# Block substitution of a gated delta rule moved into the projection's last tiles, and the loop's gate differences moved to GpSimd

### What is the reference?

```python
def gated_delta_chunked(q, k, v, beta, g, s0):
    incl, strict = tri_masks()
    q, k, v, beta, g = map(to_chunks, (q, k, v, beta, g))
    gc = jnp.cumsum(g, axis=-1)
    decay = jnp.exp(jnp.where(incl, gc[..., :, None] - gc[..., None, :], -jnp.inf))
    kk = jnp.einsum("nbhid,nbhjd->nbhij", k, k)
    a_mat = jnp.where(strict, beta[..., :, None] * kk * decay, 0.0) + jnp.eye(CHUNK, dtype=kk.dtype)
    rhs = jnp.concatenate([v * beta[..., None], k * (beta * jnp.exp(gc))[..., None]], axis=-1)
    sol = lax.linalg.triangular_solve(a_mat, rhs, left_side=True, lower=True, unit_diagonal=True)
    ...
    qk = jnp.einsum("nbhid,nbhjd->nbhij", q, k) * decay
    def step(s, xs):
        qd, kd, u_c, w_c, qk_c, al = xs
        v_new = u_c - jnp.einsum("bhck,bhkv->bhcv", w_c, s)
        o = jnp.einsum("bhck,bhkv->bhcv", qd, s) + jnp.einsum("bhij,bhjv->bhiv", qk_c, v_new)
        s = s * al[..., None, None] + jnp.einsum("bhck,bhcv->bhkv", kd, v_new)
        return s, o
```

### Which lines change?

- The twelve Key products move from tiles 11 to 14 to tiles 9 to 12, and the gates' running sums from tile 12 to tile 11, with the copies and stores behind them; ScalarE's queue now stores the Key products. Context projections alternate between two PSUM banks, and Key products between two others.
- The 16x16 blocks of a Key product are loaded once for both directions: half of the partitions now hold another chunk, not the other direction. The decays of the two directions lie side by side in the free dimension.
- A masked addition ahead of the exponential replaces a minimum ahead of it and a masking multiplication behind it.
- The 15 substitution steps are spread over nine places in tiles 13, 14 and 15.
- Two of the twelve stores of the inverses are issued at the end of the projection; the other ten follow the first loads of the core.
- In the core loop GpSimd computes the gate differences (`gate`), with an addition of a large negative number in place of the minimum. ScalarE's `decays` and first `differences` of the next pair move later.

```diff
+    def store_start(self, eng, c, u):
+        w, q = c % 2, c // 2
+        src = self.start_blocks[u][64 * w:64 * w + 64, q]
+        eng.dma_start(self.dram(self.start_dram, (2 * c + u) * CHUNK_AT, [BLOCK_AT, 64], [P, BLK], [1, BLK]), src).then_inc(
+            self.sem(f"start_stored{c if u == 0 else [1, 0, 5, 4, 3, 2].index(c)}"), 16)
...
-        grams_at = {(11, 1): [0], (12, 1): [1, 2, 3], (13, 0): [4, 5, 6], (13, 1): [7, 8, 9], (14, 0): [10, 11]}
+        grams_at = {(9, 1): [0], (10, 0): [1, 2], (10, 1): [3, 4], (11, 0): [5, 6], (11, 1): [7, 8], (12, 0): [9, 10], (12, 1): [11]}
...
-                    if (i, n) == (12, 0):
+                    if (i, n) == (11, 1):
                         gates()
...
-                def start_blocks(dve):
-                    a, x, one = square16(near), square16(start), lambda v, n, m: v.to_broadcast([P, 6, n, m])
-                    dve.wait_ge(near_in, 16 * 12)
-                    dve.wait_ge(decays_done, 1)
-                    dve.wait_ge(unit_made, 2)
-                    self.dve.after(dve, dve.tensor_tensor(near, near, decays, ALU.mult))
-                    for s in range(BLK - 1):
+                def substitute(dve, begin, end):
+                    a, x, one = square16(decays, 6), square16(start, 6), lambda v, n, m: v.to_broadcast([P, 6, n, m])
+                    if begin == 0:
+                        dve.wait_ge(near_in, 16 * 6)
+                        dve.wait_ge(decays_done, 1)
+                        dve.wait_ge(unit_made, 2)
+                        both = decays.rearrange("p (u n) -> p u n", u=2)
+                        dve.tensor_tensor(both, both, near.rearrange("p (u n) -> p u n", u=1).to_broadcast([P, 2, 768]),
+                                          ALU.mult).then_inc(steps_done, 1)
+                    for s in range(begin, end):
...
+                steps_at = {(13, 0): (0, 3), (13, 1): (3, 4), (13, 2): (4, 5), (14, 0): (5, 7), (14, 1): (7, 8), (14, 2): (8, 9),
+                            (15, 0): (9, 12), (15, 1): (12, 13), (15, 2): (13, 15)}
...
+                        if (i, n) in steps_at:
+                            substitute(dve, *steps_at[i, n])
...
-                    if i == 14:
-                        start_blocks(dve)
...
-                pool.wait_ge(own_in, 16 * 4)
-                self.pool.after(pool, pool.tensor_scalar(own_gates, own_gates, self.C("sign"), None, ALU.mult))
-                e = square16(decays)
-                self.pool.after(pool, pool.tensor_tensor(e, by_row(own_gates), by_col(own_gates), ALU.subtract))
-                pool.tensor_scalar(decays, decays, 0.0, None, ALU.min).then_inc(decays_made, 1)
+                pool.wait_ge(own_in, 16 * 8)
+                pool.tensor_tensor(e[0], by_row(gate[0]), by_col(gate[0]), ALU.subtract)
+                self.pool.after(pool, pool.tensor_tensor(e[1], by_col(gate[1]), by_row(gate[1]), ALU.subtract))
+                pool.tensor_tensor(flat, flat, self.C("neg16").rearrange("p (c n) -> p c n", c=1).to_broadcast([P, 6, BLK * BLK]),
+                                   ALU.add).then_inc(decays_made, 1)
                 pool.wait_ge(decays_act, 1)
-                pool.tensor_tensor(e[0:64], e[0:64], by_row(own_betas)[0:64], ALU.mult)
-                self.pool.after(pool, pool.tensor_tensor(e[64:P], e[64:P], by_col(own_betas)[64:P], ALU.mult))
-                pool.tensor_tensor(flat, flat, low, ALU.mult).then_inc(decays_done, 1)
+                pool.tensor_tensor(e[0], e[0], by_row(beta[0]), ALU.mult)
+                pool.tensor_tensor(e[1], e[1], by_col(beta[1]), ALU.mult).then_inc(decays_done, 1)
...
-                def gate(p, u):
-                    st, g = pairs[p]
-                    dve.wait_ge(gate_in[u], 16 * (p + 1))
...
-                    self.dve.after(dve, dve.tensor_tensor(buf[u]["dt"], gates[u], col(self.gate_sum, u, g, order[u][st]),
-                                                          ALU.subtract))
-                    dve.tensor_tensor(buf[u]["dt"], buf[u]["dt"], neg[u], ALU.min).then_inc(s["min"], 1)
...
+                def gate(p, u):
+                    st, g = pairs[p]
+                    pool.wait_ge(gate_in[u], 16 * (p + 1))
...
+                    self.pool.after(pool, pool.tensor_tensor(buf[u]["dt"], gates[u], col(self.gate_sum, u, g, order[u][st]),
+                                                             ALU.subtract))
+                    pool.tensor_tensor(buf[u]["dt"], buf[u]["dt"], neg[u], ALU.add).then_inc(s["min"], 1)
...
                     if p + 1 < len(pairs):
                         for u in range(2):
+                            gate(p + 1, u)
                             weigh_gram(p + 1, u)
```

More of the change, by code:

```diff
@@ L78 @@
           ("neg_b", 128),
-          ("levels", 3 * P), ("low16", 256), ("sign", 1), ("tri64", 128), ("stri", 128),
+          ("levels", 3 * P), ("neg16", 256), ("tri64", 128), ("stri", 128),
           ("swa", 256), ("causal", 256), ("iota_e", 32), ("iota_g", 4), ("grp", 32), ("slot0", 32),
@@ L114, in constant_tables @@
          "tri_f": row <= col, "tri_b": row >= col,
-         "neg_f": np.where(row <= col, 0.0, NEG), "neg_b": np.where(row >= col, 0.0, NEG),
+         "neg_f": np.where(row <= col, 0.0, -1e9), "neg_b": np.where(row >= col, 0.0, -1e9),
          "tri64": (row <= col) & (row // 64 == col // 64), "stri": row < col}
@@ L118, in constant_tables @@
     low = np.arange(BLK)[:, None] > np.arange(BLK)[None, :]
-    t["low16"] = np.tile(-low.astype(float).reshape(1, -1), (P, 1))
-    t["sign"] = np.where(row < 64, 1.0, -1.0)
+    t["neg16"] = np.tile(np.where(low, 0.0, -1e9).reshape(1, -1), (P, 1))
     dist = row + P - np.arange(2 * P)[None, :]
@@ L704, in gdn_project @@
         decays, stage = self.cols(f + 10892, 6 * BLK * BLK), [self.cols(f + 12428 + 512 * i, 512) for i in range(3)]
-        near, start = self.cols(self.x0, 6 * BLK * BLK), self.cols(self.x0 + 1536, 6 * BLK * BLK)
+        near, ahead, start = self.cols(self.x0, 768), self.cols(self.x0 + 768, 768), self.cols(self.x0 + 1536, 6 * BLK * BLK)
         part, own_gates, own_betas = self.cols(self.x0 + 3072, 384), self.cols(self.x0 + 3456, 96), self.cols(self.x0 + 3552, 96)
@@ L709, in gdn_project @@
         zero = self.cols(self.x0, CHUNK_AT // P)
-        gram_made, gram_kept, banks_free = self.sem("gram_made"), self.sem("gram_kept"), self.sem("gate_sums_kept")
-        gram_stored, start_stored = [self.sem(f"gram_stored{i}") for i in range(3)], self.sem("start_stored")
+        gram_made, gram_kept = self.sem("gram_made"), self.sem("gram_kept")
+        gram_stored = [self.sem(f"gram_stored{i}") for i in range(3)]
         zeroed_dram, own_in, near_in = self.software_sem("start_zeroed"), self.sem("own_rows_loaded"), self.sem("near_loaded")
         decays_made, decays_act, decays_done = self.sem("near_decays_made"), self.sem("near_decays_act"), self.sem("near_decays_done")
-        unit_made, starts_made = self.sem("start_unit_made"), self.sem("starts_made")
-        gram_bank = [7, 4, 5, 6]
-        grams_at = {(11, 1): [0], (12, 1): [1, 2, 3], (13, 0): [4, 5, 6], (13, 1): [7, 8, 9], (14, 0): [10, 11]}
-        square16 = lambda a: a.rearrange("p (c r k) -> p c r k", c=6, r=BLK)
-        by_row = lambda a: a.rearrange("p (c r k) -> p c r k", c=6, k=1).to_broadcast([P, 6, BLK, BLK])
-        by_col = lambda a: a.rearrange("p (c r k) -> p c r k", c=6, r=1).to_broadcast([P, 6, BLK, BLK])
+        unit_made, steps_done, starts_made = self.sem("start_unit_made"), self.sem("start_steps"), self.sem("starts_made")
+        grams_at = {(9, 1): [0], (10, 0): [1, 2], (10, 1): [3, 4], (11, 0): [5, 6], (11, 1): [7, 8], (12, 0): [9, 10], (12, 1): [11]}
+        square16 = lambda a, n=3: a.rearrange("p (c r k) -> p c r k", c=n, r=BLK)
+        by_row = lambda a: a.rearrange("p (c r k) -> p c r k", c=3, k=1).to_broadcast([P, 3, BLK, BLK])
+        by_col = lambda a: a.rearrange("p (c r k) -> p c r k", c=3, r=1).to_broadcast([P, 3, BLK, BLK])
+        self.start_blocks = [square16(ahead), square16(start[:, 768:1536])]
         def raw_free(dve, i):
@@ L749, in _, with load_near @@
                     sp.dma_start(self.mod_slot(n), self.ins["mods"][n]).then_inc(self.mod_loaded(n), 16)
[L751 to L761, removed]
+                def load_near(q):
+                    for w in range(2):
+                        sp.dma_start(square16(near)[64 * w:64 * w + 64, q],
+                                     self.dram(self.gram_dram, (2 * q + w) * CHUNK_AT, [BLOCK_AT, 64], [P, BLK], [1, BLK])
                                      ).then_inc(near_in, 16)
@@ L768, in _ @@
                             self.mod_load(sp, n)
+                    if i == 10:
+                        sp.wait_ge(zeroed_dram, 16 * 12)
+                        for n in range(3):
+                            sp.wait_ge(gram_stored[n], 16 * (2 - (n > 0)))
+                        load_near(0)
                     if i == 11:
```

(135 more changed lines are left out.)

6 lines of the change are left out of this document (1 added, 5 removed).

### What did one profiled run look like?

How to read it: one execution, slowest core, us unless ns; L and a number is a source line. 1 busy time by engine, 2 the same in 40 slices (tenths; PEclk the granted TensorE clock), 3 DMA queues, 4 the chain that set the end, 5 groups by cost and what they waited for, 6 DMA issues and landing times. The chain is left out here.

```text
span 2729.3 us, 32816 instructions
## 1 busy us (share of the span) xinstructions
PE 2487.0 (91%) x12134; PEld 1604.4 (59%) x12134; DVE 1504.6 (55%) x3004; ACT 572.5 (21%) x1196; POOL 186.4 (7%) x167
## 2 busy tenths in 40 slices
PE   5999869999999999798898899999899998899998
PEld 3888758885688888586543233332687543333332
DVE  3877477776788977675432333334655632333334
ACT  3223246553201100112311001000123411000000
POOL 1000224440000000000100000000000000000000
PEclk8999889999999999898999899999998999999999
DMA  9331544326455467231159999999321059999998
GB/s 390 130 111 50 142 116 124 94 78 255 154 168 171 147 212 236 93 139 70 43 226 413 420 419 419 419 419 383 102 77 47 33 242 416 419 419 419 419 419 351
DMA packets 177818, 641.90 MB, mean 235 GB/s; under 512 B 40864, under 2 KB 72176, under 8 KB 127728
## 3 DMA queue, kind: packets, MB, share of 16 engines
q1 hardware_dynamic: 168976, 611.19, 58.6%
q0 software_dynamic: 6080, 22.10, 2.1%
q10 hardware_dynamic: 2592, 6.39, 0.6%
HBM read 619.78 MB, written 19.83 MB: 234 GB/s over the span
## 5 line engine op out<-in xcount | busy, mean ns | idle before, releaser
L536 PE MATMUL bank<-arena 128*128 128x256 f32 x1776 | 416.7, 389 | 41.2 <-DVE arena L621 21.6
L3474 PE MATMUL bank<-arena 128*32 128x512 f32 (+2 forms) x2048 | 405.4, 609 | 30.9 <-DMA arena<-in_w 18.1
L536 PEld LDWEIGHTS bank<-arena 128*128 128x128 f32 x1776 | 342.4, 195 | 111.3 <-issue 34.4
L3474 PEld LDWEIGHTS bank<-arena 128*32 128x32 f32 (+2 forms) x2048 | 134.6, 132 | 276.6 <-issue 265.8
L3502 PE MATMUL bank<-arena 128*32 128x512 f32 (+2 forms) x1024 | 210.6, 635 | 35.9 <-DMA arena<-in_w 32.7
L3516 PE MATMUL bank<-arena 128*128 128x512 f32 x448 | 219.7, 614 | 5.5 <-DVE arena L3637 1.8
L272 PE MATMUL bank<-arena 128*128 128x512 f32 (+1 forms) x608 | 211.6, 503 | 0.9 <-PEq L2913 0.9
L3651 DVE SCALAR_TENSOR_TENSOR arena<-bank,arena 128x512 f32<-128x512 f32 x224 | 168.2, 751 | 73.5 <-PE bank L3516 61.5
L3502 PEld LDWEIGHTS bank<-arena 128*32 128x32 f32 (+2 forms) x1024 | 69.1, 136 | 172.5 <-issue 168.4
L272 PEld LDWEIGHTS bank<-arena 128*128 128x128 f32 x608 | 114.5, 189 | 94.3 <-issue 87.3
L3516 PEld LDWEIGHTS bank<-arena 128*128 128x128 f32 x448 | 71.4, 188 | 151.6 <-DVE arena L3651 90.0
(11 more groups left out here) (513 smaller groups left out, 3643.0 us busy)
## 6 DMA issues: line engine op xcount, KB each, us to landing
arena<-in_w SPq DMA_DIRECT2D x384, 1024.0 KB, 24.4
arena<-in_dense SPq DMA_DIRECT2D x180, 512.0 KB, 4.7
arena<-in_mods SPq DMA_DIRECT2D x128, 512.0 KB, 4.7
arena<-core_rows SPq DMA_DIRECT2D x48, 256.0 KB, 3.8
core_starts<-arena POOLq DMA_DIRECT2D x12, 516.0 KB, 12.2
arena<-core_grams SPq DMA_DIRECT2D x24, 256.0 KB, 4.5
arena<-core_starts SPq DMA_DIRECT2D x24, 256.0 KB, 5.2
arena<-in_xT SPq DMA_DIRECT2D x2, 2048.0 KB, 10.6
```

Of the source, the lines that this page charges most:

```text
L536: mm = pe.matmul(out, w[:, k, :], x[:, k, :], start=(k == 0), stop=(k == K1 - 1))
L3474: mm = pe.matmul(self.bank[2 + t][part, :], xT[i % 2][:, 2 * q + k, part], w[j][:, k, t, :], start=(q == 0 and k == 0), stop=(q == 3 and k ...
```

### How fast was the old version?

| | |
|---|---|
| Median of 3 runs | 2730.9 us (2724.29 to 2733.78) |
| Profiled execution: time, span | 2731.05 us, 2729.3 us |
| Granted TensorE clock, mean of the span | 0.964 |
| PE (TensorE) busy | 2487.0 us, 91% |
| DVE (VectorE) busy | 1504.6 us, 55% |
| ACT (ScalarE) busy | 572.5 us, 21% |
| POOL (GpSimd) busy | 186.4 us, 7% |

### Faster or slower?

Faster: a run takes 0.98% less time than it did.

The changed kernel takes 2706.11 us (median of 5 runs, 2697.85 to 2708.37), against 2730.04 us for the kernel before measured beside it. The ratio is 0.9902 with a 95% interval of 0.9886 to 0.9917: 24 us, or 0.98%, faster. The profiled execution has a span of 2704.3 us, 25.0 us less than before.

What follows compares the result with a forecast made beforehand. Two stretches were taken to set the end: the projection's end, where TensorE waits for VectorE, and the core loop. Gains of 4 + 15 + 2 = 21 us gave 2710 us, range 2697 to 2719 us.

Steps and rivals of the forecast that it cites:

- its term for the loop: Core loop: TensorE's idle 2.16 us goes in seven pairs, 15 us, plus about 2 us in the four earlier pairs.
- a slow clock behind the long idle time at the end of the projection: Projection's end: 24 matmuls take 8.24 us where 32 took 7.08 us earlier; some 3 us go to a slow clock.
- GpSimd having room: Core loop: gate differences add about 5 us to GpSimd's some 10 us in a pair of 21.7 us, so they fit.
- The slow way that the prediction feared: Decays 15 us later than forecast, GpSimd limiting the loop at 1 us a pair: near 2742 us; slower given 0.02.
- The projection's share: End of the projection: substitution spread over three tiles gains the stage only about 4 us of the possible 24.
- 324 us was forecast: End of the projection: the decays' chain, which ended at 328.79 us before, was put to end near 324 us.
- One step of it: Projection, tile 13: VectorE, and soon TensorE, would wait for the decays, due near 324 us.
- nothing downstream takes the gain back: Behind the changed stretches: the whole 21 us gain was to remain in the kernel's time.

### Why was the prediction right, and where its steps were not?

**The time.** 2710 us was forecast, in a range of 2697 to 2719 us; 2706.11 us was measured. The main cause is in the core loop: one direction's gate difference stood in VectorE's queue behind level 4, the first of the three levels by which a pair grows its inverses, and ahead of copies that TensorE waited for. Taking it out lets TensorE run through. With the loop's part alone the kernel took 2706.27 us against 2729.73 us, and the twelve pairs 220.12 us instead of 243.78 us. That the forecast lies only 4 us off is partly luck: its term for the loop was 6.6 us short, and the profiled execution came out 2.8 us longer behind the loop, in a stretch that the change does not touch.

**The loop's size was short.** The forecast was 17 us: TensorE's wait of 2.16 us in seven pairs, 15 us, and 2 us in the early pairs. The mechanism was right, but the loop gained 23.6 us, 1.2 us of it in the early pairs. What it left out was the clock. Behind that wait, four of the seven pairs ran some matmuls at a lower granted clock: eight took 1.92 us instead of 1.06 us at a granted clock of 0.50, and a pair 23.3 us instead of 21.7 us, which is 1.6 us in each of four pairs, some 6 us. The other 17 us are what was forecast. With the wait gone, by GpSimd or by another place on VectorE, the granted clock was 1.00 throughout the pairs and none was that long; with only the projection changed, four of seven were long again. The prediction had counted a slow clock behind the long idle time at the end of the projection, where it saw 3 us, but not behind seven short ones; it took every pair at 21.7 us, and the pair whose rows it read was one of the three in which the clock held. In the Trainium skill, the page "TensorE: Matmul & The Clock Gate", Part 1, says that TensorE's clock follows how busy the engine has lately been, with a half-rate state; the pairs agree in kind, since eight matmuls took 1.8 times their usual duration behind the wait, at half the clock.

**The place counted more than the engine.** The prediction spoke of GpSimd having room, and it had: 13.5 us of work in a pair of 19.4 us, 3.6 us more than before where 5 us were forecast. The slow way that the prediction feared did not come, and its price of 2742 us does not add up: 15 us, and 1 us in each of twelve pairs, give 2737 us on top of the forecast, or 2754 us if the loop's 17 us are lost as well. But with the differences still on VectorE, only behind level 6, the loop took 224.70 us and the kernel 2709.84 us. On the old place the two operations of one direction took 1.78 and 1.41 us beside GpSimd's work, and TensorE waited for the copies behind them; on the new place, with GpSimd idle, they took 0.68 and 0.69 us, and in the pairs of 19.5 us TensorE waited for nothing.

**The projection's share agrees with its forecast, but only within the noise.** The forecast was 4 us out of a possible 24 us. In the profiled execution the core's first matmul came 4.6 us earlier, 0.8 us of it won ahead of the moved work. With the projection's part alone the kernel took 2726.44 us against 2729.73 us: 3.3 us less, 1.1 to 6.6 us by the interval. Yet in that profiled execution nothing was left of it at the first pair, since the stretch from the core's first matmul to there took 23.4 us instead of 19.3 us; why is not settled. And with the projection unchanged, in the kernel with the loop's part alone, the core's first matmul came 2.0 us earlier as well. The reason why so little was to be had is shown: the substitution was not the only thing that the end waited for. It needs the decays, the exponentials of gate differences that scale the near products, and their chain of a store, a load, GpSimd and ScalarE ended at 322.20 us where 324 us was forecast. With GpSimd's start on that chain 5.5 us later, the substitution began 3.3 us later and the first pair 4.1 us later, so the chain has little slack.

**One step of it failed.** VectorE was to stand waiting for the decays in tile 13. It did not wait: it reached the substitution at 323.26 us, 1.1 us behind them, because GpSimd's work on the decays had slowed it. A filtered row, four operations of VectorE, took 8.43 instead of 4.18 us, and two weight sums took 1.85 and 2.31 us instead of 0.69 us each. With GpSimd held back until the row was done, the row took 4.18 us and VectorE did wait, 5.07 us. In the Trainium skill, the page "SBUF — State Buffer", section "SBUF: two separate sides", describes a port pair shared by VectorE and GpSimd: of a VectorE operation with two inputs from SBUF and a GpSimd operation that reads SBUF, whichever starts first holds the pair for its whole instruction, and the other is blocked. The traces agree: one filter operation, begun 0.8 us behind a GpSimd operation of 3.50 us, took 3.55 us and ended 0.8 us behind it, and VectorE's operations with an input in PSUM stayed at 0.41 us.

**Not foreseen in the projection** were TensorE's waits of 2.29 us in tile 10 for the inverse norms of the keys and 5.40 us in tile 12. The latter is ScalarE's queue order: its copy of a Key product stands behind a SiLU that needs VectorE's last filtered row of tile 11. With the 9.26 us of tile 13 they make up 17 us of waits where 24.7 us (21.6 and 3.1 us) stood before. The wait ahead of the core grew by 2.2 us besides, as the last substitution steps, a copy and two stores end the stage behind TensorE's last tile.

**What stays open.** That nothing downstream takes the gain back was not tested. Behind the loop the changed kernel's profiled execution was 2.8 us longer than before, but that stretch varied between 2098 and 2103 us over the profiled executions of all six kernels, and none of the changes touches it. For the same reason it is not settled whether the projection's 3.3 us add to the loop's 23.5 us: together the two parts gave 24 us, and the kernel with the loop's part alone was as fast as the whole change (2706.27 and 2706.11 us). ScalarE's new order in the loop was not tried alone.

### What carries over to other kernels?

A wait of 2.16 us on the engine that sets the pace cost 1.6 us more wherever the clock dropped behind it, so count short waits that repeat, and look at the granted clock of the windows behind them. Before moving work to another engine, look at what stands behind it in its queue: shifting it to a place where nobody waits gave four fifths of this loop's gain. And when a long serial piece is spread out, follow its other inputs first: here removing 21.6 us of idle time returned 3 to 4 us, because the decays, 1.1 us ahead of the first step, came only 6.6 us sooner.

### What did the runs show of the hardware?

GpSimd's elementwise work slowed VectorE's operations whose inputs both lie in SBUF by a factor of 2 to 5 (0.69 us to 1.41, 2.31 and 3.39 us) where it had begun first, and left those with an input in PSUM as they were (0.41 to 0.42 us). A VectorE operation that began 0.15 us ahead of GpSimd's kept its 0.69 us. A filter operation of 1.02 us once took 3.55 us. The granted clock fell to 0.50 behind a wait of only 2.16 us, though not each time: in four pairs of seven, in two kernels.
